# The norm ahead of the second block's layer 1 made in two halves, latent tokens first

## What was changed

The last down tile of layer 0 is summed in two passes of 256 columns over the same three weight units, latent tokens first (bank of the tile), then context tokens (bank 6). The sums of squares and the inverse roots are made apart for each half, in banks 4 and 5; the latent half's two TensorE steps stand inside the context pass, at its slabs 5 and 12. Scaling, high parts and low parts go through the 16 half slabs in `HALF_ORDER`: latent slabs 0 to 5, context 0 to 5, then 6 and 7 of either. The values follow the same order: units 0 to 2 for latent tokens, then for context tokens, then unit 3; the context half's two TensorE steps stand after unit 0 and inside unit 2. Scaled latent slabs are kept in `CF` in place of `TB2`. Blank lines and a function that is never called are cut.

```diff
@@ -120,6 +120,9 @@
 ROW, DOT = -1, -2
+HALF_ORDER = [(s, c) for c in range(2) for s in range(KS - 2)] + [(s, c) for c in range(2) for s in (KS - 2, KS - 1)]
 def stream():
@@ -326,6 +329,12 @@
             return ap.unsqueeze(2).broadcast_to([ap.shape[0], ap.shape[1], n])
+        def scaled_half(s, c, beside_hidden):
+            if beside_hidden and c == 0:
+                return CF[:].rearrange("p w k t -> p (w k t)")[:, s * T:(s + 1) * T]
+            return TB2[:, s, c * T:(c + 1) * T]
         def half(h):
             return slice(64 * (h % 2), 64 * (h % 2) + 64)
@@ -681,6 +690,127 @@
                 units[3] = unit()
                 part(3, units, (2, 3), "c_split", False)
                 part(3, units, (0, 1), "x_split", True)
+                for b in range(4):
+                    read_by(b, "v_freed")
+            def half_sums(c, sq):
+                b, last = 4 + c, sq.shape[1] - 2
+                if b in held:
+                    pe.wait_ge(*held[b])
+                if c == 0:
+                    pe.wait_ge(S("sq_used"), me.nth("sq_used", 2))
+                    me.nth("sq_ready", KS // 2)
+                pe.wait_ge(S("sq_ready"), me.nth("sq_ready"))
+                for k in (0, 1, last, last + 1):
+                    for t in range(TT):
+                        ins = nc.tensor.matmul(bank[b][:, 0:TT], sq[:, k, c * T + t * P:c * T + (t + 1) * P],
+                                               PICK[:, NTOK - 1 - t:NTOK - 1 - t + TT],
+                                               start=(k == 0 and t == 0), stop=(k == last + 1 and t == TT - 1))
+                ins.then_inc(S("ms_ready"), 1)
+                read_by(b, "ms_eps")
+            def half_spread(c):
+                b = 4 + c
+                pe.wait_ge(S("r_tok"), me.nth("r_tok"))
+                pe.wait_ge(*held[b])
+                for t in range(TT):
+                    ins = nc.tensor.transpose(bank[b][:, t * P:(t + 1) * P],
+                                              GR[:, 3, TT * c + t:TT * c + t + 1].broadcast_to([P, P]), cst("ident"))
+                ins.then_inc(S("r_spread"), 1)
+                if c == 1:
+                    held[4] = held[5] = (S("t_ready"), me.nth("t_ready", 2 * KS))
+            def last_tile_by_halves(slabs, rhs, sq, spread_at):
+                units, b0 = [], me.next_tile()
+                for c in range(2):
+                    b = b0 if c == 0 else 6
+                    if b in held:
+                        pe.wait_ge(*held[b])
+                    o = bank[b][:, 0:T]
+                    for s in range(slabs):
+                        if c == 0 and s % 8 == 0:
+                            units.append(unit())
+                        if c == 1 and s == 5:
+                            half_sums(0, sq)
+                        if c == 1 and s == spread_at:
+                            half_spread(0)
+                        (hi, lo), w = units[s // 8], slice((s % 8) * P, (s % 8 + 1) * P)
+                        xh, xl = (x[:, c * T:(c + 1) * T] for x in rhs(s))
+                        nc.tensor.matmul(o, hi[:, w], xh, start=(s == 0), stop=False)
+                        nc.tensor.matmul(o, hi[:, w], xl, start=False, stop=False)
+                        ins = nc.tensor.matmul(o, lo[:, w], xh, start=False, stop=(s == slabs - 1))
+                        if c == 1 and s % 8 == 7 and s != slabs - 1:
+                            ins.then_inc(S("unit_done"), 1)
+                    ins.then_inc(S("lat_made" if c == 0 else "unit_done"), 1)
+                    read_by(b, "wo_lat" if c == 0 else "wo_freed")
+                if spread_at >= slabs:
+                    half_spread(0)
...
+            def values_by_halves():
+                def part(u, c, done, between=None):
+                    hi, lo = units[u]
+                    given = ("l_split", "x_split")[c]
+                    for i in range(4):
+                        k, t = (i // 2, 2 * c + i % 2) if u < 3 else (i % 2, 2 * c + i // 2)
+                        s, cols = 2 * u + k, slice(k * VW, (k + 1) * VW)
+                        if i == 2 and between is not None:
+                            between()
+                        if i in (0, 2) and u < 3 or i < 2 and u == 3:
+                            pe.wait_ge(S(given), me.nth(given))
+                        if s == 0 and t in held:
+                            pe.wait_ge(*held[t])
+                        o = bank[t][:, 0:VW]
+                        xh, xl = NHI[:, s, t * P:(t + 1) * P], NLO[:, s, t * P:(t + 1) * P]
+                        nc.tensor.matmul(o, xh, hi[:, cols], start=(s == 0), stop=False)
+                        nc.tensor.matmul(o, xl, hi[:, cols], start=False, stop=False)
+                        ins = nc.tensor.matmul(o, xh, lo[:, cols], start=False, stop=(s == 7))
+                        if s == 7 and t != 3:
+                            ins.then_inc(S("v_made"), 1)
+                    if done:
+                        ins.then_inc(S("unit_done"), 1)
+                units = {}
+                for u in range(3):
+                    units[u] = unit()
+                    part(u, 0, False, (lambda: half_spread(1)) if u == 2 else None)
+                    if u == 0:
+                        half_sums(1, SQF)
+                for u in range(3):
+                    part(u, 1, True)
+                units[3] = unit()
+                part(3, 0, False)
+                part(3, 1, True)
                 for b in range(4):
                     read_by(b, "v_freed")
@@ -1030,9 +1160,7 @@
                 if l == 0:
                     first_values()
                 else:
-                    spread_scales("r_tok", "r_spread", NTOK)
-                    held[4] = (S("t_ready"), me.nth("t_ready", 2 * KS))
-                    tm(4, VW, "x_split")
+                    values_by_halves()
                 def rotate(t):
@@ -1310,9 +1438,12 @@
                 fm_side_by_side(AHEAD, n, rhs, "up_freed", "x_split")
                 for m in range(AHEAD, 2 * FT):
                     fm(KS, n, rhs, "up_freed")
-                for m in range(KS):
+                for m in range(KS - 1 if uc else KS):
                     fm(FT, n, lambda s: (HHI[:, s, 0:n], HLO[:, s, 0:n]), "wo_freed", "hid_split" if m == 0 else None)
-                    stats_behind(m, n, SQF)
+                if uc:
+                    last_tile_by_halves(FT, lambda s: (HHI[:, s, :], HLO[:, s, :]), SQF, 12)
+                else:
+                    stats_behind(KS - 1, n, SQF)
             spread_scales("r_tok", "r_spread")
@@ -1387,12 +1518,35 @@
             summed = [0]
-            def residual(n, units, sq):
+            def shift_by_halves(l, shift, beside_hidden, sq, sq_at, root_at, rests, split_at=None):
+                guess(GR[:, 0, 0:TT], GR[:, 2, 0:TT], "ms_eps")
+                if -1 in rests:
+                    rest()
+                for i, (s, c) in enumerate(HALF_ORDER):
+                    if i == sq_at:
+                        act.wait_ge(S("wo_freed"), me.nth("wo_freed"))
+                        A(sq[:, sq.shape[1] - 1, T:TC], X[:, KS - 1, T:TC], ACT.Square).then_inc(S("sq_ready"), 1)
+                    if i in rests:
+                        rest()
+                    if i == split_at:
+                        split_to(me.u + 1 + AHEAD)
+                    if i == root_at:
+                        guess(GR[:, 0, TT:], GR[:, 2, TT:], "ms_eps")
+                    act.wait_ge(S("t_ready"), me.nth("t_ready"))
+                    A(NHI[:, s, c * T:(c + 1) * T], scaled_half(s, c, beside_hidden), ACT.Identity,
+                      bias=MOD[:, l, shift + s, c:c + 1]).then_inc(S("xh_ready"), 1)
+            def residual(n, units, sq, halves=False):
                 ring = sq.shape[1]
                 for m in range(KS + 2):
+                    if halves and m == KS + 1:
+                        act.wait_ge(S("wo_lat"), me.nth("wo_lat"))
+                        A(sq[:, ring - 1, 0:T], X[:, KS - 1, 0:T], ACT.Square).then_inc(S("sq_ready"), 1)
+                        continue
                     if m < KS:
-                        rest(units)
+                        rest(1 if halves and m == KS - 1 else units)
                     if m >= 3 and m % 2 == 1 and m < KS:
                         act.wait_ge(S("wo_freed"), me.nth("wo_freed", 2))
                         if m - 3 >= ring:
@@ -1653,8 +1807,7 @@
                 n = TC if uc else T
                 seqs = 2 if uc else 1
                 if l > 0:
-                    guess(GR[:, 0, :], GR[:, 2, :], "ms_eps")
-                    shift_hi(l, TC, SH1, (2, 5))
+                    shift_by_halves(l, SH1, True, SQF, 3, 4, (-1, 2, 4, 13))
                     act.wait_ge(S("x_split"), me.nth("x_split", KS))
                 def values(v):
@@ -1840,7 +1993,7 @@
                         act.wait_ge(S("hid_ready"), me.nth("hid_ready"))
```

(105 more changed lines are left out.)

## The computation

```python
def rmsnorm_2(t, g):
    tf = t.astype(jnp.float32)
    y = tf * lax.rsqrt(jnp.mean(tf * tf, axis=-1, keepdims=True) + EPS)
    return (y * g.astype(jnp.float32)).astype(t.dtype)

def modulate(t, shift, scale):
    return t * (1 + scale) + shift

def conv_ffn(h, w_up, cw, cb, w_down):
    u = dwconv3(h @ w_up, cw, cb)
    a, b = jnp.split(u, 2, axis=-1)
    return (jax.nn.silu(a) * b) @ w_down

# end of layer 0
        x = x + g2 * conv_ffn(h, ffn_w_up[layer], ffn_conv_w[layer], ffn_conv_b[layer], ffn_w_down[layer])
            xc = xc + g2c * conv_ffn(hc, ffn_w_up[layer], ffn_conv_w[layer], ffn_conv_b[layer],
                                     ffn_w_down[layer])
# start of layer 1
        u = modulate(rmsnorm_2(x, norm_mix_g[layer]), sh1, sc1) @ w_in[layer]
        uc = modulate(rmsnorm_2(xc, norm_mix_g[layer]), sh1c, sc1c) @ w_in[layer]
```

## Baseline

| | |
|---|---|
| time, median of 3 (range) | 1456.6 us (1455.43 to 1456.76) |
| the profiled execution's own time | 1457.03 us |
| its span | 1455.2 us |
| TensorE matmul busy | 1384.0 us (95%) |
| VectorE busy | 1043.5 us (72%) |
| ScalarE busy | 709.5 us (49%) |
| TensorE's share of the chain that ended last | 81% (VectorE 8%, ScalarE 7%) |

### Its profile

The page is one execution under the profiler, slowest core; times in us unless marked ns, Lnnn a source line. Parts: engine busy times, 40 slices in busy tenths (PEclk is TensorE's granted clock), DMA queues, the critical chain, the costliest instruction groups (busy, mean ns, idle before and its releaser), DMA issues.

```text
span 1455.2 us, 21853 instructions
## 1 busy us (share of the span) xinstructions
PE 1384.0 (95%) x8475; PEld 1190.6 (82%) x8475; DVE 1043.5 (72%) x1993; ACT 709.5 (49%) x1191; POOL 48.0 (3%) x67
## 2 busy tenths in 40 slices
PE   6999999998999999898999999999899988899997
PEld 5777887878988887577888888888788867899997
DVE  6697686977769885646798898666443756788854
ACT  5537566366544642644443443322245636566643
POOL 0000000000000012000000000000000210000000
PEclk9999999999999999898999999999899999999999
DMA  7643456335376531031445445577333331455553
GB/s 262 218 159 123 154 177 219 130 94 174 125 251 217 171 98 58 15 102 44 145 159 162 157 159 164 191 252 252 110 114 107 113 103 59 131 195 180 180 189 96
DMA packets 61943, 218.52 MB, mean 150 GB/s; under 512 B 7024, under 2 KB 9072, under 8 KB 61456
## 3 DMA queue, kind: packets, MB, share of 16 engines
q1 hardware_dynamic: 59200, 205.55, 43.3%
q0 software_dynamic: 2496, 11.56, 2.3%
q10 hardware_dynamic: 144, 0.00, 0.0%
HBM read 216.04 MB, written 1.05 MB: 149 GB/s over the span
## 4 chain that ended last, share of the span: by engine, by line
PE 81%; DVE 8%; ACT 7%; issue 2%; DMA 1%; DVEq 0%; SPq 0%; ACTq 0%
PE bank L574 20%; PE bank L576 19%; PE bank L575 19%; PE bank L590 5%; ACT WHI L1325 2%; PE bank L1149 1%; DVE WLO L1862 1%; DVE DP L1955 1%; ACT L1325 1%; PE bank L635 1%; PE bank L637 1%; PE bank L636 1%; DMA RAWB<-in_ws 1%; DVE NLO L2295 1%; PE bank L1282 1%
## 5 line engine op out<-in xcount | busy, mean ns | idle before, releaser
L1862 DVE TENSOR_TENSOR WLO<-RAWB,WHI 128x1024 fp32r<-128x1024 f32 (+1 forms) x276 | 328.7, 1193 | 200.9 <-ACT WHI L1325 200.0
L574 PE MATMUL bank<-NHI,WHI 128*128 128x256 f32 (+1 forms) x1392 | 463.2, 333 | 9.1 <-DVE WLO L1862 8.0
L576 PE MATMUL bank<-NHI,WLO 128*128 128x256 f32 (+1 forms) x1392 | 457.4, 329 | 0.0
L575 PE MATMUL bank<-NLO,WHI 128*128 128x256 f32 (+1 forms) x1392 | 457.4, 329 | 0.0
L1325 ACT ACTIVATE WHI<-RAWB 128x1024 fp32r<-128x1024 f32 (+1 forms) x276 | 283.2, 1028 | 205.4 <-PE bank L576 118.7
L574 PEld LDWEIGHTS bank<-NHI,WHI 128*128 128x128 f32 x1392 | 264.3, 190 | 43.2 <-issue 11.6
L575 PEld LDWEIGHTS bank<-NLO,WHI 128*128 128x128 f32 x1392 | 264.4, 190 | 24.7 <-issue 1.4
L576 PEld LDWEIGHTS bank<-NHI,WLO 128*128 128x128 f32 x1392 | 264.4, 190 | 23.5
L1955 DVE CUSTOM_DVE_ANT_0 DP<-RAWB,CREP,PRM 128x1024 f32<-128x1024 f32 x120 | 153.9, 1283 | 8.7 <-DMA RAWB<-in_ws 3.1
L1325 ACT ACTIVATE CF<-bank,PRM 128x512 f32<-128x512 f32 (+1 forms) x88 | 59.1, 671 | 177.0 <-PE bank L576 175.3
L574 PE MATMUL bank<-HHI,WHI 128*128 128x512 f32 (+1 forms) x352 | 119.1, 338 | 0.0
(11 more groups left out here) (326 smaller groups left out, 1910.7 us busy)
## 6 DMA issues: line engine op xcount, KB each, us to landing
RAWB<-in_ws SPq DMA_DIRECT2D x364, 512.0 KB, 3.4
RAWB<-in_ws SPq DMA_DIRECT2D x32, 384.0 KB, 3.6
NB<-in_nab POOLq DMA_DIRECT2D x12, 256.0 KB, 3.4
CREP<-in_crep POOLq DMA_DIRECT2D x2, 1024.0 KB, 6.6
K<-in_c POOLq DMA_DIRECT2D x2, 896.0 KB, 5.8
K<-in_c POOLq DMA_DIRECT2D x1, 1344.0 KB, 9.0
X<-in_xt SPq DMA_DIRECT2D x4, 256.0 KB, 4.9
X<-in_xt POOLq DMA_DIRECT2D x1, 1024.0 KB, 6.8
```

The source lines that it names most:

```text
L574: nc.tensor.matmul(o, hi[:, w], xh, start=(i == 0), stop=False)
L575: nc.tensor.matmul(o, hi[:, w], xl, start=False, stop=False)
L576: ins = nc.tensor.matmul(o, lo[:, w], xh, start=False, stop=(i == slabs - 1))
L1862: V.tensor_tensor(WLO[:, k % SPL, 0:w], RAWB[:, u % RAW, 0:w], WHI[:, k % SPL, 0:w].bitcast(F32), ALU.subtract).then_inc(S("lo_ready"), 1)
```

## A guess before measuring

TensorE was taken to bound the kernel (95% busy). Values 16.4 us, sums and spreads 3 us and waits of 3 to 4 us made about 23.3 us for 29.6, giving 1450.5 us (1448.3 to 1454.0, 8 times in 10).

## Timing with the edit

Run time stayed within half a per cent, down by 0.32%.

| | before | changed |
|---|---|---|
| time, median of 22 runs each (range) | 1457.03 us (1453.72 to 1464.06) | 1452.74 us (1450.69 to 1457.05) |
| ratio of the changed kernel to the one before, 95% interval | | 0.9968 (0.9960 to 0.9976) |
| the profiled execution's own time | 1457.03 us | 1452.27 us |
| its span | 1455.2 us | 1450.4 us |
| TensorE / VectorE / ScalarE busy | 1384.0 / 1043.5 / 709.5 us | 1383.6 / 1044.1 / 710.1 us |

By the ratio the gain is 0.32% of the time, 4.7 us (3.5 to 5.8); the two medians lie 4.3 us apart. The busy times are the same within 0.6 us on each engine, so what went is waiting, not work.

The account below looks back on a forecast made before the run.

Parts of the forecast that it names:

- halving the tile costs nothing by itself: Last down tile: 512 columns step in about 0.226 us, 256 in 0.115 us, so 132 halves last as long as 66.
- the latent chain runs beside the context pass: Last down tile: latent chain starts about 7.7 us before the tile ends; TensorE then goes on without the 9.1 us gap.
- the two rounds of sums and spreads: TensorE behind the last down tile: formerly in the gap, an estimated 3 us, part of it now inside the tile.
- The 96 value matmuls: TensorE behind the tile: 96 matmuls of 384 columns, about 0.17 us each by interpolation, 16.4 us.
- The waits: Behind the last down tile: some 3 to 4 us around the second root and at the last two slabs.
- the stages behind move up with the stretch: After the values: later stages move up with the gain near 6 us.
- VectorE's 12.6 us for 16 half slabs: Modulation before the values: two half slabs take 1.57 us, 16 take 12.6 us, under what TensorE takes for them.
- the values' low clock before: Start of the values in the kernel before: granted clock 0.53; the change was to let TensorE go on at full clock.
- The way to the other side: Waits between halves hold values at clock 0.53: 12 us more, about 1462 us; chance of slower by over 0.2%: 0.07.

Follow-up runs that it names:

- the three variants of the changed kernel: Changed kernel with one part undone each: latent sums and spread behind the context pass, ratio 1.0038; halved tile undone, 1.0021; order of the values undone, 1.0006.

## Looking back

### Why the prediction was right in its direction, and where it missed

The main cause of the measured gain: VectorE's modulation for layer 1 starts 7.75 us earlier against the last down tile (14.44 us behind the tile's first matmul in place of 22.19), because the latent half's residual, squares, sums, root and spread run beside the tile's context pass. With the sums and the spread alone moved behind that pass, all else of the change kept, the kernel took 1461.80 us, 1.0038 times the kernel before (1.0023 to 1.0053) where the whole change is 0.9968 times (0.9960 to 0.9976). VectorE then started 5.5 us later; its part also lasted 3.7 us longer, beside a granted clock of 0.50, and that second share was not tried by itself. The change also needs its order of the values: with that alone undone VectorE started as early as in the changed kernel, and the ratio was 1.0006 (0.9994 to 1.0018).

The prediction said 1450.5 us, a gain near 6 us; 1452.74 us was measured, a gain of 4.7 us by the ratio. The stretch from the first matmul of the last down tile to the tile behind the values is 5.04 us shorter (39.81 us in place of 44.85). Point by point:

- That halving the tile costs nothing by itself held: 256 columns step in 0.117 us and 512 in 0.234 us, so the two passes last as long as one tile. (The prediction's 0.115 and 0.226 us divide a window by all matmuls that touch it, and so come out a little short; 66 steps of 0.115 us are 7.6 us, and with 0.117 us the 7.7 us that it gave.) The Trainium skill, page "TensorE: Matmul & The Clock Gate", section "Back-to-back issue gap", puts the isolated gap at the columns over 2.4 GHz plus 2.5 ns, by estimate 109 ns for 256 columns. Here the matmuls are no isolated ones but a stream with a weight load before each; this trace has 117 ns, and the trace decides.
- That the latent chain runs beside the context pass and TensorE goes on without the gap at full clock held: the last down matmul starts at 1044.22 us, the first value matmul at 1044.34 us, the granted clock is 1.00.
- The size was off. From the start of the last down matmul to the tile behind the values the prediction counted 23.3 us, in place of 29.6 before; it is 24.6 us, taken as the stretch of 39.81 us less the 15.23 us that the whole tile took up to the start of its last matmul in the kernel before (1027.62 to 1042.85 us). The term that was mis-sized most is the two rounds of sums and spreads, an estimated 3 us. Each half's sums hold TensorE for 1.70 us (1036.33 to 1038.03 us) and each spread for about 0.14 us, 3.7 us in all. Splitting the tokens makes them no cheaper: 16 short matmuls before, 32 rows of the trace, and twice 8 now, twice 16 rows. The 96 value matmuls take 16.7 us (0.174 us each) in place of 16.4; the last 0.4 us are the last down matmul's own step and the slower first steps behind the sums and the spread. The waits, 3 to 4 us in the forecast, are 3.8 us: the 22.3 us from the first value matmul (1044.34) to the tile behind (1066.64), less 16.7 us of values and 1.8 us of the second sums and spread. That this size came out is in part luck: the forecast placed them around the second root and at the last two slabs, and 1.1 us of them are the wait at the end for ScalarE to empty the last bank of values, which it did not name.
- That the stages behind move up with the stretch held but for 1.0 us: from the tile behind the values to the end it is 383.76 us in place of 382.73. The loss also shows in the three variants of the changed kernel (383.93 to 384.05 us); its cause stays open.
- The step that failed in kind: VectorE's 12.6 us for 16 half slabs were put "under what TensorE takes for them". It is VectorE, with ScalarE's high parts and the weight splits between, that paces most of the values in both kernels. In the kernel before the chain that ended last holds no row of TensorE between VectorE's first scaling (1049.81 us) and the end of its last low part; here are its last links (start us, us, what):

```profile
1065.86 0.40 DVE TB L2287
1066.29 0.52 ACT NHI L1325
1066.83 0.50 DVE NLO L2295
1067.46 0.41 PE bank L635
```

In the changed kernel the chain holds rows of TensorE until the second spread, and none from there to the tile behind the values:

```profile
1052.64 0.49 DVE TB L2490
...
1062.55 0.50 DVE NLO L2499
...
1064.03 1.04 ACT WHI L1456
1065.08 0.53 ACT V L1456 x2
...
1066.64 0.50 PE bank L583
```

- Hence the clock was misjudged too. The prediction counted the values' low clock before as part of what the change gives back. With extra matmuls put into the gap of the kernel before, the values ran at full clock, TensorE waited for VectorE instead, and VectorE's part (17.51 us) and the rest behind it (5.13 us against 5.15) stayed as they were. That the sum still came out near is in part luck: it added up TensorE's time, and what moved the end was when VectorE could begin, with an order of the values that let TensorE follow.
- The way to the other side, values held at the low clock by waits between the halves, did not come about in the changed kernel. It did for a while where the sums and the spread stood behind the pass: the clock was 0.50 from 1047 to 1057 us there, the second sums took 3.41 us in place of 1.84, and the time was above that of the kernel before. It did too where only the order of the values was undone: 16 matmuls of the values stepped in 0.32 us (the forecast's 0.29 us is again a window divided by its count), in a part that TensorE paces, and by estimate they cost at most 2.3 us. So the low clock cost nothing where VectorE ended the waits, and can have cost something where TensorE did.

The Trainium skill, page "Perfetto Trace Analysis", section "Identifying the Most-Contended Engine", warns that matmul busy time says little of TensorE's headroom. This trace agrees, here by way of the clock: at the start of the values of the kernel before TensorE was busy 5.00 of 5.00 us at a granted clock of 0.53, and the same matmuls stepped in 0.32 us there and in 0.174 us later.

One more thing stays open: of the 4.3 us by which VectorE's part grew, the rows show the context residual (0.47 us), the second root and the wait for its spread (0.92 us), and a third weight split (0.96 us and its wait for ScalarE), but none was taken out alone.

### What to carry to other kernels

Where a norm stands between two products, split the last tile of the first by tokens, so that one half's reduction runs beside the other half's matmuls, and order the next product so that it has work while the second reduction is made; here either step without the other gave nothing. Before counting a low clock or a busy engine as the cost of a stretch, follow the waits to the engine that ends it: speeding up an engine that then waits for another gives nothing back. Halving the tokens does not save short reduction matmuls: each half brings its share, and in all they take as long as before, so count all of them.

### What the runs showed of the hardware

The granted clock fell without TensorE standing idle. With the extra matmuls in the kernel before, TensorE was busy 5.00 of 5.00 us from 1042 to 1047 us, with 16 matmuls of four columns (32 rows of the trace) behind the wide ones, and the clock was 0.76 over these 5 us: 1.00 up to 1044.1 us, 0.50 from 1045 us on; the 13 matmuls of 256 columns that followed without a gap stepped in about 0.22 us, where 0.117 us is full speed. In the changed kernel 8 matmuls of two columns (16 rows, 1.70 us) between wide ones left it at 1.00.
